# Choosing the experts of the first 256 tokens in a stage of its own

## The chip, the cores and the metric

The kernel runs on one core of a Trainium2 chip. The metric is device time in microseconds (us), the median of several runs. TensorE (PE in the profile) multiplies, VectorE (DVE) and ScalarE (ACT) work elementwise, GpSimd (POOL) does some subtractions and issues the gathers, SyncE (SP) issues most transfers.

## The reference

One decoder layer with three mixers (windowed attention, gated linear attention, attention into a memory) for 1024 prompt tokens and 8 x 4 sample tokens, and behind it a layer of 16384 one-neuron experts (PEER), which takes most of the time:

```python
q = (xb @ wq).reshape(P_BLOCK, P_HEADS, 2, half)          # 8 heads, 2 x 128
s1 = einsum('thd,nd->thn', q[:, :, 0], k1)                # 128 scores
s2 = einsum('thd,nd->thn', q[:, :, 1], k2)
v1, i1 = top_k(s1, 16); v2, i2 = top_k(s2, 16)
cand = v1[..., :, None] + v2[..., None, :]                # 256 sums
sc, sel = top_k(cand, 16)                                 # 16 experts a head
gate = softmax(sc)
hid = einsum('thkd,td->thk', u_tab[eidx], xb)
act = gelu(hid) * gate
out = einsum('thk,thkd->td', act, v_tab[eidx])
```

The window mixer adds a bias by distance (`rel_bias`) to its scores.

## The kernel before

All features lie across the 128 partitions, the 1056 tokens along the free axis. `project` multiplies the normed input with 19 weight pieces; each goes through one buffer `raw`: load (SP), round to float32r (ACT), remainder (DVE, semaphore `low`), three products (`exact_product`). The pieces come in the order of the list `pieces`: two feature pieces f, two of `bv` (b), f, b, b, the values' piece a, then f to the end. At its start GpSimd writes `skew`, the bias spread over 128 rows, to memory and reads it back shifted into `m.bias`.

The expert layer treats two groups of tokens differently.

*Tokens 0 to 255* (two tiles of 128, `GT = 2`): for each token's 128 chosen experts the rows of u and v are gathered from memory, one row per partition (`gather_rows`, an indirect DMA of 512 KB on GpSimd's queue, six buffers `ROWS`), and summed on VectorE (`row_job`): 512 jobs in the order of `row_jobs`, u for the hidden value, v for the output. A gather waits until the row sum six jobs back has freed its buffer.

*The other 800 tokens*: every expert is computed. The u table has 128 tiles of 128 experts. For each tile, PE does 48 matmuls of 400 columns, ACT takes the GELU and stores it (`kept`). A gate matrix in memory (`gates`) holds each token's gates, zero where an expert was not chosen, and the output stage multiplies the two and then with v.

The stages, in order:

1. `norm_and_split`: second norm, and the first 256 tokens turned into rows (`y_rows`, `n_rows`).
2. `choose_experts`, all 1056 tokens in 9 tiles. Its jobs are 16 query tiles "q" (256 and 2 x 400 columns) and table tiles "u", in turns: turn n holds query tile n + 1, then two or three table tiles, then the scores of query tile n. Each job is loaded (SP, two buffers), rounded (ACT, ring of three), and its remainder taken (GpSimd, `wq_low`). VectorE picks: for each head two halves of 16 best of 128 (even half, then odd half), and behind the odd half 16 best of 256 sums, the indices and the gates. The last five of 40 table tiles (`EARLY`) stand in the last turn, behind the last scores.
3. `build_gate_matrix`: 100 groups of 8 tokens in 25 blocks; a table tile in quarters beside each of the first 24 blocks (`BESIDE`).
4. `finish_hidden`: the other 64 table tiles, four PSUM bank pairs, and four row sums beside each, 256 in all.
5. `add_outputs`: 32 groups of the v table, and the other 256 row sums.

PE's wait ahead of a table tile in stage 2, and the score groups:

```python
if n and kind == "u":
    pe.wait_ge(gelu_done, 2 * n)
...
for g in range(3):
    u = 3 * n + g
    if u >= 2:
        pe.wait_ge(sc_kept, u - 1)
```

Of the kernel before, what the change touches and what calls it, by code (L numbers as in the profile page):

```python
# [13 lines left out]
P = 128  # L14
# [26 lines left out]
EARLY = 40  # L41
BESIDE = 24
GR = 4
ROWS = 6
ROWS_BESIDE = 4
# [152 lines left out]
def norm_and_split(nc, m, sem):  # L198
# [3 lines left out]
    with ExitStack() as ctx:  # L202
# [3 lines left out]
        squared, summed, rooted, inv, scaled, high, x_turned, n_turned = (  # L206
            sem(f"n2_{x}") for x in
            ("squared", "summed", "rooted", "inverted", "scaled", "high", "x_turned", "n_turned"))
# [7 lines left out]
        with nc.Block() as block:  # L216

            @block.scalar
            def _(act):
# [13 lines left out]
                act.wait_ge(x_turned, KT)  # L233
                act.wait_ge(n_turned, KT)
                for i in range(GT):
                    for rows, bank in ((m.y_rows[i], 4 + 2 * i), (m.n_rows[i], 2 * i)):
                        act.copy(rows, m.ps[:, bank:bank + 2, :].rearrange("p b (h c) -> p (b h) c", c=TG))

            @block.tensor
            def _(pe):  # L240
                for k in range(KT):
                    for i in range(GT):
                        mm = pe.transpose(m.ps[:, 4 + 2 * i + k // 4, k % 4 * P:k % 4 * P + P], m.x2[:, k, i * P:i * P + P], ident)
                    mm.then_inc(x_turned, 1)
# [7 lines left out]
                for k in range(KT):  # L252
                    pe.wait_ge(scaled, k + 1)
                    for i in range(GT):
                        mm = pe.transpose(m.ps[:, 2 * i + k // 4, k % 4 * P:k % 4 * P + P], full[:, k, i * P:i * P + P], ident)
                    mm.then_inc(n_turned, 1)
# [53 lines left out]
def project(nc, m, d, sem):  # L310
# [10 lines left out]
    with ExitStack() as ctx:  # L321
# [20 lines left out]
        with nc.Block() as block:  # L342
# [1117 lines left out]
def choose_experts(nc, m, d, sem):  # L1460
# [14 lines left out]
    jobs = [("q", 0)] + [job for turn in turns for job in turn]  # L1475
    with ExitStack() as ctx:
        def sb(name, shape, dt=F32):
            return ctx.enter_context(nc.sbuf_tensor(name, shape, dt))
# [5 lines left out]
        q = sb("pq", [P, 2, T])  # L1484
        sc = sb("psc", [P, AHEAD, NT, NK])
        top = sb("ptop", [P, 2, NT, TOPK])
        idx = sb("pidx", [P, 2, NT, TOPK], U32)
        idf = sb("pidf", [P, 2, NT, TOPK], BF16)
        picked = sb("ppicked", [P, 2 * NT, TOPK, TOPK], BF16)
        iota = sb("piota", [P, TOPK], BF16)  # L1490
        cand = m.spare[:, 0:NT * TOPK * TOPK].rearrange("p (t a b) -> p t a b", t=NT, a=TOPK)
        best = m.spare[:, 2304:2448].rearrange("p (t k) -> p t k", t=NT)
        expo = m.spare[:, 2448:2592].rearrange("p (t k) -> p t k", t=NT)
        pos = sb("ppos", [P, NT, TOPK], U32)
        half = sb("phalf", [P, 2, NT, TOPK], U32)
        halff = sb("phalff", [P, 2, NT, TOPK], BF16)
        tot = sb("ptot", [P, NT])
        w_loaded = [sem("wq_loaded0"), sem("wq_loaded1")]
        kept_stored = [sem("kept_stored0"), sem("kept_stored1")]
        w_high, w_low, keys_loaded, hidden, gelu_done = (  # L1500
            sem(f"wq_{x}") for x in ("high", "low", "keys_loaded", "hidden", "gelu"))
        projected, q_kept, scored, sc_kept, sc_used, seq, centred, expd = (
            sem(f"peer_{x}") for x in
            ("projected", "q_kept", "scored", "sc_kept", "sc_used", "seq", "centred", "expd"))
        with nc.Block() as block:
# [5 lines left out]
            def gate_sums(h, dve, step, after):  # L1511

                step(dve.tensor_reduce(tot[:], expo[:], AX, ALU.add))
                after(0)
                step(dve.reciprocal(tot[:], tot[:]))
                after(0)
                step(dve.tensor_tensor(m.gate[:, :, h * TOPK:h * TOPK + TOPK], expo[:],
                                       tot[:].unsqueeze(2).broadcast_to([P, NT, TOPK]), ALU.mult))
                after(0)

            @block.sync
            def _(sp):
                sp.dma_start(keys[:], d["keys"]).then_inc(keys_loaded, 16)
                for j, (kind, n) in enumerate(jobs):
                    if j >= 2:
                        sp.wait_ge(w_low, j - 1)
                    sp.dma_start(raw[:, j % 2], d["w_q" if kind == "q" else "u"][n]).then_inc(w_loaded[j % 2], 16)
# [3 lines left out]
            def _(pe):  # L1531
                def product(j):
# [6 lines left out]
                    if kind == "q":  # L1539
                        for k in range(KT):  # L1540
                            mm = exact_product(pe, m.ps[:, 0, 0:TG], [x[:, j % RING, k, :] for x in w],
                                               [x[:, k, :] for x in m.hs], k == 0, k == KT - 1)
                        mm.then_inc(projected, 1)
                    for c, (a, z) in enumerate(HALVES):
                        for k in range(KT):
                            mm = exact_product(pe, m.ps[:, (1 if kind == "q" else 3) + c, 0:DC],
                                               [x[:, j % RING, k, :] for x in w], [x[:, k, a:z] for x in m.hd],
                                               k == 0, k == KT - 1)
                        mm.then_inc(projected if kind == "q" else hidden, 1)

                def scores(n):
                    pe.wait_ge(q_kept, n + 1)
                    for g in range(3):
                        u = 3 * n + g
                        if u >= 2:
                            pe.wait_ge(sc_kept, u - 1)
                        for t in range(4 * g, min(4 * g + 4, NT)):
                            r = tile_rows(t)
                            mm = pe.matmul(m.ps[0:r, 6 + u % 2, (t % 4) * NK:(t % 4) * NK + NK],
                                           q[:, n % 2, t * P:t * P + r], keys[:, n % 2, :], start=True, stop=True)  # L1560
# [13 lines left out]
            def _(pool):  # L1574
                for j in range(len(jobs)):
                    pool.wait_ge(w_high, j + 1)
                    pool.tensor_tensor(w[1][:, j % RING], raw[:, j % 2], w[0][:, j % RING].bitcast(F32),  # L1577
                                       ALU.subtract).then_inc(w_low, 1)

            @block.scalar  # L1580
            def _(act):
                def round_weights(j):
# [3 lines left out]
                    if j >= RING:  # L1586
                        kind, n = jobs[j - RING]
                        if kind == "q":
                            act.wait_ge(projected, 3 * n + 3)
# [4 lines left out]
                def keep_hidden(e):  # L1594
                    if e >= 2:
                        act.wait_ge(kept_stored[e % 2], 16 * (e // 2))
                    for c, (a, z) in enumerate(HALVES):
                        act.wait_ge(hidden, 2 * e + c + 1)
                        act.activation(hid[:, e % 2, a:z], m.ps[:, 3 + c, 0:DC], ACT.Gelu).then_inc(gelu_done, 1)  # L1599
                    act.wait_ge(gelu_done, 2 * e + 2)  # L1600
                    act.dma_start(d["kept"][e], hid[:, e % 2]).then_inc(kept_stored[e % 2], 16)

                def keep_scores(n):
                    if n >= AHEAD:
                        act.wait_ge(sc_used, n - AHEAD + 1)
                    for g in range(3):
                        u = 3 * n + g
                        act.wait_ge(scored, u + 1)
                        r, k = (P, 4) if g < 2 else (T - TP, 1)
                        act.copy(sc[0:r, n % AHEAD, 4 * g:4 * g + k, :],  # L1610
                                 m.ps[0:r, 6 + u % 2, 0:k * NK].rearrange("p (t k) -> p t k", k=NK)).then_inc(sc_kept, 1)

                def keep_queries(n):
                    act.wait_ge(projected, 3 * n + 3)
                    if n >= 2:
                        act.wait_ge(scored, 3 * (n - 1))
                    act.copy(q[:, n % 2, 0:TG], m.ps[:, 0, 0:TG])
                    act.copy(q[:, n % 2, TG:T].rearrange("p (c t) -> p c t", c=2), m.ps[:, 1:3, 0:DC]).then_inc(q_kept, 1)
# [865 lines left out]
```

## Time and profile before

| what | value |
|---|---|
| median of 3 runs | 4345.15 us (4343.4 to 4349.7) |
| profiled execution: its time | 4344.95 us |
| profiled execution: span | 4343.2 us |
| PE busy, share of the span | 3913.2 us, 90% |
| DVE busy | 2575.6 us, 59% |
| ACT, POOL busy | 1203.1 us, 1049.0 us |
| mean granted PE clock | 0.939 |

"Busy" is the time in which an engine has an instruction under way; matmuls overlap, so a busy PE need not be at its peak. A wait is put down to the instruction whose end came last.

### The profile page before, as it was taken

Reading aid. Unit: us, or ns where it says so; the run is one execution under the profiler, and the core shown is the slowest. Engines: PE = TensorE matmul, PEld = TensorE weight load, DVE = VectorE, ACT = ScalarE, POOL = GpSimd, SP = SyncE. Lnnn points to the kernel's source line nnn. Section 1 sums busy time; section 2 is a strip of 40 time slices with the busy share of each in tenths; the row PEclk is TensorE's granted clock in tenths of the full one; section 3 lists DMA queues with packets and bytes.
Section 4 is the critical chain, followed back from the end, with each engine's and each line's share of the span. In section 5 each row is a group of like instructions: output and inputs, shape, how many; then the busy total and the mean of one; then the engine's idle time right before and its main releaser. Section 6 shows DMA issues by size and latency. Waiting matters only on the chain. (4 is left out here: it accounts for less than half of the span.)

```text
span 4343.2 us, 55276 instructions
## 1 busy us (share of the span) xinstructions
PE 3913.2 (90%) x21975; PEld 3699.0 (85%) x21975; DVE 2575.6 (59%) x4489; ACT 1203.1 (28%) x1885; POOL 1049.0 (24%) x713
## 2 busy tenths in 40 slices
PE   4799875659999969999989998999979999999998
PEld 3799554538888859999989998999979999999998
DVE  3100435352222158686977775666668888888886
ACT  2111424221111122222277772222212222222221
POOL 1000100000000022222156665665522222222221
PEclk8899777569999989999999999999989999999999
DMA  2301020011111012222134448999988888878885
GB/s 97 74 30 40 8 78 20 12 36 44 44 43 68 30 47 74 80 76 79 69 148 180 178 172 319 353 349 355 348 303 278 271 276 276 270 269 271 277 278 179
DMA packets 287365, 694.92 MB, mean 160 GB/s; under 512 B 22225, under 2 KB 133505, under 8 KB 283179
## 3 DMA queue, kind: packets, MB, share of 16 engines
q1 hardware_dynamic: 193171, 367.85, 25.4%
q0 software_dynamic: 75072, 271.23, 17.7%
q10 hardware_dynamic: 18912, 53.04, 3.1%
q8 instruction: 132, 2.16, 0.2%
q14 instruction: 78, 0.64, 0.0%
HBM read 578.38 MB, written 114.16 MB: 159 GB/s over the span
## 5 line engine op out<-in xcount | busy, mean ns | idle before, releaser
L76 PE MATMUL ps<-x_act_high,x_v_high 128*128 128x400 f32 x2048 | 706.6, 345 | 27.6 <-DVE x_v_low L2190 27.6
L77 PE MATMUL ps<-x_act_low,x_v_high 128*128 128x400 f32 x2048 | 704.0, 344 | 0.0
L78 PE MATMUL ps<-x_act_high,x_v_low 128*128 128x400 f32 x2048 | 702.7, 343 | 0.0
L1957 POOL DMA_INDIRECT rows<-in_v,row_of x256 | 243.1, 950 | 757.8 <-DVE xn L1986 725.8
L1957 POOL DMA_INDIRECT rows<-in_u_rows,row_of x256 | 327.1, 1278 | 369.5 <-DVE row_hid L1983 313.3
L76 PEld LDWEIGHTS ps<-x_act_high,x_v_high 128*128 128x128 f32 x2048 | 385.8, 188 | 28.9 <-issue 28.9
L2199 DVE TENSOR_TENSOR xn<-xn,ps 128x400 f32<-128x400 f32 x512 | 291.5, 569 | 175.1 <-PE ps L78 175.1
L77 PEld LDWEIGHTS ps<-x_act_low,x_v_high 128*128 128x128 f32 x2048 | 385.1, 188 | 0.0
L78 PEld LDWEIGHTS ps<-x_act_high,x_v_low 128*128 128x128 f32 x2048 | 384.9, 188 | 0.1
L76 PE MATMUL ps<-hd_high,h_u_high 128*128 128x400 f32 x1024 | 353.5, 345 | 13.7 <-DVE h_u_low L2062 13.7
L77 PE MATMUL ps<-hd_low,h_u_high 128*128 128x400 f32 x1024 | 352.0, 344 | 0.0
L78 PE MATMUL ps<-hd_high,h_u_low 128*128 128x400 f32 x1024 | 351.1, 343 | 0.0
L2152 ACT CAST x_act_high<-x_act_raw 128x800 fp32r<-128x800 f32 x128 | 110.3, 861 | 860.5 <-DVE x_act_raw L2179 860.2
L1986 DVE SCALAR_TENSOR_TENSOR xn<-rows,row_hid,xn 128x1024 f32<-128x1024 f32 x256 | 328.3, 1283 | 1.1 <-DMA rows<-in_v,row_of 1.1
L76 PE MATMUL ps<-hd_high,wq_high 128*128 128x400 f32 x896 | 309.6, 346 | 17.1 <-ACT kept_act L1599 17.1
L1811 POOL TENSOR_TENSOR gm_wgt<-gm_hot,gm_gate 128x768 f32<-128x768 bf16 x100 | 276.4, 2764 | 177.4 <-PE ps L1840 89.8
L77 PE MATMUL ps<-hd_low,wq_high 128*128 128x400 f32 x896 | 308.9, 345 | 0.0
L1983 DVE CUSTOM_DVE_ANT_1 rows<-rows,xn 128x1024 f32<-128x1024 f32 x256 | 305.3, 1220 | 5.7 <-DMA rows<-in_u_rows,row_of 5.5
L78 PE MATMUL ps<-hd_high,wq_low 128*128 128x400 f32 x896 | 307.6, 343 | 0.0
L76 PE MATMUL ps<-x_high_again,w_spare 128*128 128x352 f32 x768 | 269.5, 351 | 39.9 <-DVE x_low L1370 31.1
L78 PE MATMUL ps<-x_high_again,w_spare 128*128 128x352 f32 x768 | 250.1, 326 | 0.0
L1577 POOL TENSOR_TENSOR wq_low<-wq_raw,wq_high 128x1024 fp32r<-128x1024 f32 x56 | 138.9, 2482 | 458.0 <-ACT wq_high L1592 458.0
(345 smaller groups left out, 8007.0 us busy)
## 6 DMA issues: line engine op xcount, KB each, us to landing
x_v_raw<-in_v SPq DMA_DIRECT2D x128, 512.0 KB, 9.6
gates<-gm_out SPq DMA_DIRECT2D x25, 2048.0 KB, 7.2
x_g<-gates SPq DMA_DIRECT2D x32, 1600.0 KB, 10.1
x_act_raw<-kept SPq DMA_DIRECT2D x128, 400.0 KB, 5.0
h_u_raw<-in_u SPq DMA_DIRECT2D x64, 512.0 KB, 6.8
kept<-h_hid ACTq DMA_DIRECT2D x64, 400.0 KB, 6.8
wq_raw<-in_u SPq DMA_DIRECT2D x40, 512.0 KB, 3.4
kept<-kept_act ACTq DMA_DIRECT2D x40, 400.0 KB, 2.4
```

The source lines that it names most:

```text
L76: pe.matmul(out, w[0], x[0], start=first, stop=False)
L77: pe.matmul(out, w[0], x[1], start=False, stop=False)
L78: return pe.matmul(out, w[1], x[0], start=False, stop=last)
L1577: pool.tensor_tensor(w[1][:, j % RING], raw[:, j % 2], w[0][:, j % RING].bitcast(F32), ALU.subtract).then_inc(w_low, 1)
L1811: pool.tensor_tensor(wgt[:, q, 0:G8 - 2], hot2[:, q, :, 0:G8 - 2].rearrange("p n t -> p t n"), gate[:, cols].unsqueeze(2).broadcast_to([P, ...
L1957: pool.indirect_dma_start(m.rows[:, s % ROWS, :], None, src, bass.IndirectOffsetOnAxis(ap=m.row_of[:, t, k:k + 1], axis=0)).then_inc(r.loa ...
L1983: dve.tensor_tensor_reduce(row, row, m.n_rows[t], 1.0, 0.0, ALU.mult, ALU.add, hid[:, t, k:k + 1]).then_inc(r.used, 1)
L1986: dve.scalar_tensor_tensor(m.y_rows[t], row, hid[:, t, k:k + 1], m.y_rows[t], ALU.mult, ALU.add).then_inc(r.used, 1)
L2152: sc.copy(act_high[:, g % 2, i], act_raw[:, g % 2, i]).then_inc(act_highs, 1)
L2199: dve.tensor_tensor(dst, dst, m.ps[:, x % 8, 0:DC], ALU.add).then_inc(added, 1)
```

## The change

1. `choose_experts` is called twice, with a record `c` of what it works on. The first call takes tokens 0 to 255 (two tiles, 256 columns a query tile, 13 table tiles `US`), the second the other 800 (seven tiles, 90 table tiles `UD`). The query weights are loaded and rounded in both. The table tiles are spread evenly over turns 1 to 15; turn 16 is empty.
2. In the second call GpSimd issues row gathers between its remainders, 16 a turn (`ROWS_TURN`), VectorE does 16 row sums at the start and 16 after each half, and ACT takes the rows' GELU: 272 of the 512 jobs.
3. The gate matrix has 25 table tiles beside it. `finish_hidden` is gone. The output stage does the 240 row sums that are left.
4. The row jobs let table u run 40 ahead (`LEAD`) in place of 8; indices and gates have tiles of their own, and the gate matrix puts `hot1`, `wgt` and `hid` into the row buffers.
5. `y_rows` lie as 8 pieces of 128 in place of 4 of 256; the turned copies in `norm_and_split` are grouped by tile.
6. GpSimd waits for the tenth piece's remainder before it writes `skew`.

```diff
-EARLY = 40
-BESIDE = 24
+US = 13
+UD = 90
+BESIDE = 25
-ROWS_BESIDE = 4
+ROWS_TURN = 16
+LEAD = 40
...
                 pool.wait_ge(ready, 1)
+                pool.wait_ge(low, 10)
                 pool.dma_start(d["skew"], ext[:].unsqueeze(1).broadcast_to([8, P, EXT])).then_inc(skewed, 16)
...
-def choose_experts(nc, m, d, sem):
+def choose_experts(nc, m, d, sem, c, r):
...
-    for n in range(2, TURNS):
-        for _ in range(2 + n % 2):
+    for n in range(1, TURNS):
+        while e < c.count_u * n // (TURNS - 1):
             turns[n].append(("u", e))
             e += 1
-    turns[TURNS] = [("u", x) for x in range(e, EARLY)]
...
+    def upto(slot):
+        return c.rows * max(0, slot + 2)
...
+                    spans, h, bank = (c.chunks, c.h, 0) if kind == "q" else (HALVES, m.hd, 3)
+                    for i, (a, z) in enumerate(spans):
...
             @block.gpsimd
             def _(pool):
-                for j in range(len(jobs)):
+                def split(j):
                     pool.wait_ge(w_high, j + 1)
                     pool.tensor_tensor(w[1][:, j % RING], raw[:, j % 2], w[0][:, j % RING].bitcast(F32),
                                        ALU.subtract).then_inc(w_low, 1)
+
+                split(0)
+                j = 1
+                for n, turn in enumerate(turns):
+                    a, z = upto(n - 2), upto(n - 1)
+                    for i in range(len(turn)):
+                        split(j)
+                        j += 1
+                        gather_rows(pool, m, d, r, a + (z - a) * (i + 1) // len(turn))
+                    gather_rows(pool, m, d, r, z)
...
+                    if c.rows:
+                        row_gelus(act, m, r, upto(n - 3), upto(n - 2))
...
+                def row_jobs_of(slot):
+                    while r.done < upto(slot):
+                        row_job(dve, m, r)
...
+                row_jobs_of(-1)
...
+                        if s == 0:
+                            row_jobs_of(n)
...
+                    row_jobs_of(2 * h + 1)
                 dve.wait_ge(expd, HEADS)
                 gate_sums(HEADS - 1, dve, step, after)
+                if c.rows == 0:
+                    dve.scalar_tensor_tensor(m.row_of[:], c.e2, float(NK), c.e1, ALU.mult, ALU.add)
...
-    jobs = [("u", 0, k) for k in range(NK)] + [("u", 1, k) for k in range(8)]
-    for k in range(NK - 8):
-        jobs += [("v", 0, k), ("u", 1, k + 8)]
-    return jobs + [("v", 0, k) for k in range(NK - 8, NK)] + [("v", 1, k) for k in range(NK)]
+    jobs = [("u", 0, k) for k in range(NK)] + [("u", 1, k) for k in range(LEAD)]
+    for t in range(GT):
+        for k in range(NK):
+            jobs.append(("v", t, k))
+            n = k + LEAD
+            if t + 1 + n // NK < GT:
+                jobs.append(("u", t + 1 + n // NK, n % NK))
+    return jobs
...
-def gather_rows(pool, m, d, r, first, upto):
-
-    for s in range(first, min(upto, len(r.jobs))):
+def gather_rows(pool, m, d, r, upto):
+
+    while r.issued < upto:
+        s = r.issued
         kind, t, k = r.jobs[s]
         if s >= ROWS:
             pool.wait_ge(r.used, s - ROWS + 1)
...
-def finish_hidden(nc, m, d, sem, r):
...
+                    c.tag, c.h, c.chunks, c.tiles = "rowc", m.hs, [(0, TG)], list(range(GT))
+                    c.gate, c.first_u, c.count_u, c.rows = m.row_gate[:], 0, US, 0
+                    choose_experts(nc, m, d, sem, c, r)
...
+                c.tag, c.h, c.chunks, c.tiles = "densec", m.hd, HALVES, list(range(GT, NT))
+                c.e1, c.e2, c.gate, c.first_u, c.count_u, c.rows = m.e1, m.e2, m.gate, US, UD, ROWS_TURN
+                choose_experts(nc, m, d, sem, c, r)
                 if until == 9:
                     return m
                 build_gate_matrix(nc, m, d, sem)
-                r = row_sums(nc, m, sem)
-                finish_hidden(nc, m, d, sem, r)
             add_outputs(nc, m, d, sem, r)
```

## Rows read from the trace of the kernel before

**Rows 1.** Busy time by stage: from:to, length, engines, clock, DMA share, GB/s.

```profile
107.00:400.00 293.00, 265.63 (x1545) 254.26 (x1544) 27.59 (x24) 49.38 (x86) 10.29 (x17) 0.94 0.20 52
...
1554.00:2178.00 624.00, 581.30 (x3360) 566.60 (x3360) 466.35 (x1908) 157.85 (x240) 138.93 (x56) 0.99 0.22 74
2178.00:2612.00 434.00, 401.51 (x2773) 392.88 (x2773) 330.27 (x226) 336.38 (x495) 276.36 (x100) 0.98 0.46 173
2612.00:3188.00 576.00, 560.54 (x3072) 560.12 (x3072) 377.03 (x517) 122.94 (x193) 335.00 (x262) 0.99 0.95 344
3188.00:4343.20 1155.20, 1121.17 (x6144) 1119.85 (x6144) 955.53 (x1213) 232.26 (x257) 235.29 (x250) 0.98 0.79 266
```

**Rows 2.** Waits of PE beside the choice: total us, times, longest.

```profile
PE ps L76 <- ACT kept_act L1599: 17.1, 25, 0.7
PE ps L1559 <- ACT psc L1610: 12.8, 16, 0.8
```

**Rows 3.** Timeline of PE, end of the choice: start, us, [idle before].

```profile
2178.43 5.05 PE L1758 MATMUL ps<-const,rows 128*128 128x128 f32 x21 [4.08 <-PEq L1505]
```

**Rows 4.** Timeline of PE, start of finish_hidden.

```profile
2619.50 0.70 PE L76 MATMUL ps<-hd_high,h_u_high 128*128 128x400 f32 x1 [13.69 <-DVE h_u_low L2062]
...
2623.55 0.34 PE L76 MATMUL ps<-hd_high,h_u_high 128*128 128x400 f32 x1
```

**Rows 5.** DMA issues: count, median us from issue to landing.

```profile
rows<-in_u_rows,row_of POOLq DMA_INDIRECT x256, 7.0
...
skew<-ext POOLq DMA_DIRECT2D x1, 1536.0 KB, 34.1
```

**Rows 6.** Timelines of ACT and of PE in the first projection.

```profile
134.33 1.04 ACT L417 CAST w_high<-w_raw 128x1024 fp32r<-128x1024 f32 x1 [22.39 <-DMA w_raw<-in_w_f]
...
176.60 0.47 PE L76 MATMUL ps<-w_high,x_high 128*128 128x128 f32 x1 [4.58 <-DVE w_low L405]
```

**Rows 7.** Timeline of DVE: an even half, then an odd half of a choice.

```profile
1591.79 1.83 DVE L1660 MAX8 ptop<-psc 128x8 f32<-128x128 f32 x9 [37.30 <-ACT psc L1610]
...
1602.43 0.23 DVE L1682 CAST pidf<-pidx 128x144 bf16<-128x144 uint32 x1
...
2127.10 1.83 DVE L1660 MAX8 ptop<-psc 128x8 f32<-128x128 f32 x9 [5.69 <-ACT psc L1610]
...
2169.37 5.01 DVE L1711 TENSOR_REDUCE rows<-ppicked 128x144 f32<-128x2304 bf16 x2
```

**Rows 8.** Timelines of SP's queue and of PE, start of the choice.

```profile
1554.19 0.33 SPq L1523 DMA_DIRECT2D keys<-in_keys  x1
...
1561.84 0.58 PE L76 MATMUL ps<-hs_high,wq_high 128*128 128x256 f32 x1 [12.01 <-POOL wq_low L1577]
```

**Rows 9.** Timeline of ACT, GELUs of two successive table tiles.

```profile
2145.40 0.50 ACT L1599 ACTIVATE kept_act<-ps 128x400 f32<-128x400 f32 x1 [3.79 <-PE ps L78]
...
2155.06 0.50 ACT L1599 ACTIVATE kept_act<-ps 128x400 f32<-128x400 f32 x1 [3.79 <-PE ps L78]
```

**Rows 10.** Timeline of PE, scores of one half.

```profile
2123.63 1.95 PE L1559 MATMUL ps<-keys,pq 128*128 128x128 f32 x16
```

**Rows 11.** Timeline of POOL's gathers; tiles rows, wq_raw: ns min/median/max, first and last start.

```profile
2809.51 1.99 POOL L1957 DMA_INDIRECT rows<-in_u_rows,row_of  x1 [0.30 <-issue]
2811.80 0.94 POOL L1957 DMA_INDIRECT rows<-in_u_rows,row_of  x1 [0.30 <-issue]
...
L1983 DVE CUSTOM_DVE_ANT_1 rows<-rows,xn x256: 1210/1220/1261, 2621.0 to 3728.0; 128x1024 f32<-128x1024 f32 x128
...
L1685 DVE TENSOR_TENSOR rows<-ptop x72: 404/420/2635, 1617.3 to 2142.8; 128x256 f32<-128x256 f32 x64, 32x256 f32<-32x256 f32 x8
...
L1577 POOL TENSOR_TENSOR wq_low<-wq_raw,wq_high x56: 2341/2396/6753, 1559.4 to 2147.5; 128x1024 fp32r<-128x1024 f32 x56
```

**Rows 12.** Stores of gate blocks (tile gm_out); wait of PE in the output stage.

```profile
L1911 SPq DMA_DIRECT2D gates<-gm_out x25: 320/327/331, 2208.5 to 2606.9; - x25
...
PE ps L76 <- DVE x_v_low L2190: 27.6, 1, 27.6
```

More of the change, by code:

```diff
@@ L253, in _ @@
                     pe.wait_ge(scaled, k + 1)
-                    for i in range(GT):
-                        mm = pe.transpose(m.ps[:, 2 * i + k // 4, k % 4 * P:k % 4 * P + P], full[:, k, i * P:i * P + P], ident)
-                    mm.then_inc(n_turned, 1)
+                    for i in range(2):
+                        mm = turn(full, i, 2 * i, k)
+                mm.then_inc(n_turned, 1)
             @block.vector
@@ L1552, in scores @@
                     pe.wait_ge(q_kept, n + 1)
-                    for g in range(3):
-                        u = 3 * n + g
+                    for g, group in enumerate(groups):
+                        u = NG * n + g
                         if u >= 2:
                             pe.wait_ge(sc_kept, u - 1)
[L1557 to L1560, printed above, removed]
+                        for i, rows in group:
+                            mm = pe.matmul(m.ps[0:rows, 6 + u % 2, (i % 4) * NK:(i % 4) * NK + NK],
+                                           q[:, n % 2, i * P:i * P + rows], keys[:, n % 2, :], start=True, stop=True)
                         mm.then_inc(scored, 1)
@@ L1674, in _, with best16 @@
-                tiles = range(NT)
+                row_jobs_of(-1)
+                def best16(values, out, where):
+                    for i, rows in tiles:
+                        step(dve.max(out(i, rows, 0), values(i, rows)))
+                    for i, rows in tiles:
+                        after(nt - 1)
+                        step(dve.max_index(where(i, rows, 0), out(i, rows, 0), values(i, rows)))
+                    for i, rows in tiles:
+                        after(nt - 1)
+                        step(dve.match_replace(values(i, rows), out(i, rows, 0), values(i, rows), NEGK))
+                    for i, rows in tiles:
+                        after(nt - 1)
+                        step(dve.max(out(i, rows, 1), values(i, rows)))
+                    for i, rows in tiles:
+                        after(nt - 1)
+                        step(dve.max_index(where(i, rows, 1), out(i, rows, 1), values(i, rows)))
@@ L1687, in _ @@
+                    for i, rows in tiles:
+                        step(dve.tensor_tensor(cand[0:rows, i], top[0:rows, 0, i, :].unsqueeze(2).broadcast_to([rows, TOPK, TOPK]),
+                                               top[0:rows, 1, i, :].unsqueeze(1).broadcast_to([rows, TOPK, TOPK]), ALU.add))
                     after(0)
@@ L1900, in _ @@
                         gelu(n, 0)
-                for x in kept_stored:
-                    act.wait_ge(x, 16 * (BESIDE // 2))
+                n = TD // TBG
+                gelu(n - 1, 1)
+                keep(n - 1)
+                for i, x in enumerate(kept_stored):
+                    act.wait_ge(x, 16 * ((BESIDE + 1 - i) // 2))
             @block.sync
@@ L1973, in row_job @@
     kind, t, k = r.jobs[s]
-    row = m.rows[:, s % ROWS, :].rearrange("p (a c) -> p a c", c=TG)
+    sums = m.n_rows[t] if kind == "u" else m.y_rows[t]
+    row = m.rows[:, s % ROWS, :].rearrange("p (a c) -> p a c", c=sums.shape[-1])
     if s in r.first_v:
@@ L1982, in row_job @@
     if kind == "u":
-        dve.tensor_tensor_reduce(row, row, m.n_rows[t], 1.0, 0.0, ALU.mult, ALU.add,
-                                 hid[:, t, k:k + 1]).then_inc(r.used, 1)
-    else:
-        dve.scalar_tensor_tensor(m.y_rows[t], row, hid[:, t, k:k + 1], m.y_rows[t], ALU.mult,
-                                 ALU.add).then_inc(r.used, 1)
+        dve.tensor_tensor_reduce(row, row, sums, 1.0, 0.0, ALU.mult, ALU.add, hid[:, t, k:k + 1]).then_inc(r.used, 1)
+    else:
+        dve.scalar_tensor_tensor(sums, row, hid[:, t, k:k + 1], sums, ALU.mult, ALU.add).then_inc(r.used, 1)
```

273 lines of the change are left out of this document (98 added, 175 removed).

## The prediction

> **What bounds the kernel now.** I read the stage table first. From the choice of experts on, TensorE is busy 581 of 624 us beside the choice, 402 of 434 in the gate matrix, 561 of 576 in `finish_hidden` and 1121 of 1155 in the output stage [rows 1]. So PE sets the time in all four; VectorE (466 of 624 beside the choice) and the DMA engines (0.95 busy in `finish_hidden`) do not. One table tile is 48 matmuls of 400 columns; 64 of them fill 560.5 us of `finish_hidden`: 8.76 us each [rows 1].
>
> Then the rows on where PE stands still. Beside the choice it waits 17 us for a GELU (25 times) and 13 us for score copies (16 times) [rows 2]; between its last table tile and the transposes it rests 4.1 us, because five tiles run behind the last scores, beside VectorE's last choice [rows 3]. The stage change into `finish_hidden` costs 13.7 us [rows 4]. That is all there is to win here: the change makes no product fewer or narrower. The 16 query tiles keep their 72 matmuls each (24 in the new stage, 48 in the second), the 128 table tiles go 13 + 90 + 25 in place of 40 + 24 + 64. So the sum is one of idle time, gained and lost.
>
> **The change, part by part.**
>
> *Bias spread held back.* The second weight load waits 22.4 us beside the 34.1 us `skew` write [rows 5, 6], and the pieces behind it are loaded one by one through one buffer, so the values' products start at 176.6 [rows 6]. Freed, that load takes some 4 us; I follow the chain (load 4, round 1, split 1.2, the roundings in ScalarE's order behind the copies of the piece before) to 161: -16. The write now starts when the tenth piece is split and meets the load of the eleventh, when PE has one piece's products and more in hand; if that load is held up as the second was, I let PE wait 3 us and restart slowly, 5 in all (0 to 12). Net **-11** (-16 to -4).
>
> *Two choice stages in place of one.* At the end of the first, nothing is left in PE's order behind the last scores. VectorE does the odd half of a choice in 47.3 us for 9 tiles [rows 7]; two tiles take 10.5, some 2 more for small operations that do not shrink, 1.5 for gate sums and `row_of`, 0.6 until it starts. Then the start of a stage: 7.65 us from the first DMA issue to the first product [rows 8], 0.5 for the barrier, 1.5 slow clock: **+24** (21 to 28). The first stage is PE-bound otherwise (some 12 us a turn against 15 us of VectorE for two).
>
> *GELU waits.* Beside the choice a table tile that follows another must wait for its GELU, since there is one pair of PSUM banks: GELUs of successive tiles stand 9.66 us apart [rows 9], 0.92 over 8.74. Before, 25 tiles follow one; `finish_hidden` used four pairs and had no such wait. After: five in each of turns 1 to 15 of the second stage, 75. 50 x 0.92 = **+46** (42 to 47).
>
> *Scores.* The first eight score products (two PE instructions each) take 1.95 us [rows 10], 0.244 a product, and the third group waits 0.8 for a bank [rows 2]. With one or two groups in a stage that wait goes: 16 x 0.8 = **-13**.
>
> *Start of the second stage.* GpSimd now issues gathers in its queue between the weight splits. Turn 0 puts 16 of them in front of the third split. A gather takes 0.94 to 1.99 us and 0.3 between [rows 11]; from the seventh on each waits for a row sum six back, and a row needs some 7 us to land [rows 5]. The third split is then done 25 to 36 us after PE's start; PE wants it at 21. **+10** with the restart (4 to 16).
>
> *Gathers ahead of splits, the main question.* In turn n PE has a query tile and six table tiles. Its splits stand between 16 gathers; behind the fourth come gathers up to the ninth, and the seventh to ninth need buffers that VectorE frees only in its row sums after choice n-1. Choice n-1 starts about 0.6 us after PE's turn. For n odd it is an even half, 10.9 us for 9 tiles [rows 7], 8.5 for seven: the splits come in time. For n even it is an odd half: 47.3 x 7/9 = 36.8, end at 37.4. Then one row sum (1.22), three gathers (1.25 to 2.3 each) and the fifth split (2.4, up to 6.75 beside VectorE [rows 11]): 44.8 to 53.1. PE reaches that tile at 8.75 + 8.75 + 2 x 9.66 + 0.92 = 37.7. It stands 7 to 15 us; I take 11, the middle, since gathers and splits here fall into VectorE's bursts. After the 13.7 us gap before `finish_hidden` the first 12 matmuls take 4.05 us, 0.34 each [rows 4], against 0.182 later (8.76 / 48): the lower of the clock's two levels, worth 1.8 us; I add 2. Seven turns (2, 4, ... 14) x 13 = **+91** (50 to 120).
>
> What the row says of sharing: a GpSimd split takes 2.34 us at best and 6.75 at worst, a two-input VectorE sum 0.40 at best and 2.64 at worst [rows 11]. The Trainium skill (GPSIMD Engine Reference, section 1, Specifications) says that GpSimd's SBUF interfaces are shared with VectorE and contend with VectorE instructions that have two SBUF inputs; the trace agrees. Both row sums have two such inputs. By the uncontended durations the term is 7 x 9 = 63, by the longest 7 x 16.5 = 116.
>
> *End of the second stage.* All 90 tiles stand in turns 1 to 15, ahead of the last scores. Behind them: 0.6 + 36.8 us of choice, then 16 row sums (six at 1.22, ten paced by gathers and their landing: 18 to 35, I take 23), 0.9 gate sums, 1 to the transposes: 62, less the 4.1 of before: **+58** (52 to 70).
>
> *`finish_hidden` gone.* Its start, 13.7 and 1.8 of slow clock: **-15**. Its end, a wait of 27.6 us for the output stage's first loads [rows 12], stays: the gate matrix ends with stores of its own.
>
> *Gate matrix.* Blocks store 16.6 us apart (24 steps from 2208.5 to 2606.9 [rows 12]). The last, without a tile, takes at least GpSimd's 4 x 2.76 = 11.0 [rows 1] and at most 16.6; I take 13.5, so the tile adds 3 there and brings 8.76 from elsewhere: **-6** (-9 to -3).
>
> *The rest.* Prefetched rows are missing at the start of the output stage, and the stored rows are cut into 512-byte pieces: **+4** (0 to 8). Sixteen row sums fewer there buy nothing, PE being the bound. The turned copies in `norm_and_split` are the same four: 0.
>
> Sum: -11 + 24 + 46 - 13 + 10 + 91 + 58 - 15 - 6 + 4 = **+188**. The profiled execution took 4344.95 us (span 4343.2), the median of the runs is 4345.15, so 4345 + 188 = **4533 us**, 4.3% slower. With all terms at their low ends it is +119 (4464), at their high ends about +255 (4600).
>
> **The rivals.**
>
> *The gathers never hold PE.* If the odd half ends 11 us earlier, or if rounding runs far enough ahead, the +91 goes: 4533 - 91 = 4442. For it: VectorE's work per head is some 45 us of choice and 40 of row sums, against 134 us of PE. Against: the fifth split stands behind the ninth gather in one queue, whatever the averages.
>
> *GpSimd and VectorE hold each other up.* If every split beside row sums takes the 6.75 us of [rows 11], even turns lose 20 us in place of 13, and odd turns, where splits three to five fall into the burst, some 7: 7 x 7 + 8 x 7 = +105: 4638. For it: 1.99 against 0.94 for a gather [rows 11]; against: row sums come in bursts of some 25 us in 65.
>
> *Faster, other side.* Table tiles could run faster away from `finish_hidden`'s DMA traffic (0.95 against 0.22 beside the choice [rows 1]). 63 tiles move there. To end level each must save 188 / 63 = 3.0 us, so from a matmul pitch of 0.182 us down to 0.120; at half the pitch (4.4 us a tile saved) it would be 4533 - 63 x 4.4 = 4256. Against: 9.66 us from GELU to GELU beside the choice is already more than 8.76.
>
> **How the numbers follow.** Forecast (4464 to 4600) 0.72; gathers never hold PE 0.12; mutual hold-up 0.09; faster tiles 0.03; anything else 0.04. The time is the forecast's. The range goes from the first rival to just above the forecast's high end: 4440 to 4610; the second rival's price lies outside, as does the third's. A measurement of this kernel tells a change of 0.2% (9 us) from none. Every case but the third and part of "else" lies over 100 us above before: faster 0.04, same 0.02, slower 0.94.
>
> **What would show it.** In the profile after: PE waits for the split (`wq_low`) about once in every second turn of the second stage, 7 to 15 us each; GELU waits 75 times; one PE gap of about 62 us ahead of the transposes and one of about 23 between the choices; values' products at about 161. Wrong would be: splits that wait on rounding only; a last choice with PE busy beside it; table tiles off 8.76 us; VectorE late in odd turns too.

## The result, and the profile after

The changed kernel takes 4534.93 us (median of 4 runs, 4528.78 to 4537.02), the kernel before 4344.27 beside it: a ratio of 1.0435, 95% interval 1.0417 to 1.0453. Forecast were 4533 us, 4440 to 4610. The profiled execution has a span of 4535.2 us against 4343.2, 192 more.

Busy time by stage comes first: from:to, length, engines, clock, DMA share, GB/s. The rows are a stretch of the projections, the choice for 256 tokens, that for 800, the gate matrix, the output stage.

```profile
107.00:400.00 293.00, 276.38 (x1621) 264.99 (x1622) 28.83 (x25) 51.80 (x90) 10.29 (x17) 0.96 0.20 55
1543.00:1746.50 203.50, 170.62 (x1072) 169.51 (x1072) 134.35 (x510) 74.65 (x112) 73.29 (x31) 0.92 0.31 108
1746.50:2932.80 1186.30, 994.48 (x5312) 964.95 (x5312) 775.72 (x1997) 246.99 (x371) 614.68 (x377) 0.94 0.58 198
2932.80:3373.00 440.20, 410.56 (x2821) 402.09 (x2821) 329.27 (x226) 339.38 (x497) 276.25 (x100) 0.98 0.46 173
3373.00:4535.20 1162.20, 1120.28 (x6144) 1118.97 (x6144) 940.54 (x1173) 232.45 (x257) 224.13 (x240) 0.98 0.77 260
```

The choice began at 1554 in [rows 1] and begins at 1543: -11. The choice and `finish_hidden` took 624 + 576 = 1200 there, the two choice stages take 203.5 + 1186.3 = 1390: +190. The gate matrix is 6 longer, the output stage 7. In the second choice stage PE is busy 994 of 1186 us, VectorE 776: no engine is full, so waits make the length.

The waits of PE from 1543 to 2945 (total us, times, longest) answer [rows 2, 3]:

```profile
PE ps L78 <- POOL densec_wq_low L1591: 106.6, 9, 22.4
PE ps L1800 <- PEq L1524: 60.0, 1, 60.0
PE ps L78 <- ACT densec_kept_act L1623: 46.6, 68, 0.7
```

The waits for score copies (12.8 us in [rows 2]) are gone; those for a GELU went from 25 to 68; new are nine for the second stage's weight splits and one of 60 us at its end. PE's timeline places them (start, us, in brackets the idle time before):

```profile
1746.53 0.70 PE L78 MATMUL ps<-hd_high,densec_wq_high 128*128 128x400 f32 x1 [22.36 <-POOL densec_wq_low L1591]
1772.97 0.70 PE L78 MATMUL ps<-hd_high,densec_wq_high 128*128 128x400 f32 x1 [3.25 <-POOL densec_wq_low L1591]
1890.62 0.70 PE L78 MATMUL ps<-hd_high,densec_wq_high 128*128 128x400 f32 x1 [11.57 <-POOL densec_wq_low L1591]
...
2188.48 0.70 PE L78 MATMUL ps<-hd_high,densec_wq_high 128*128 128x400 f32 x1 [11.35 <-POOL densec_wq_low L1591]
...
2932.84 3.47 PE L1800 MATMUL ps<-const,e 128*128 128x128 f32 x14 [60.03 <-PEq L1524]
```

The boundary of the two choices costs 22.4 us, the start 3.3, then one gap stands in every second turn, some 148 us apart: seven, 10.4 to 12.4 us, 81 in all. GpSimd in the third of these turns, beside it:

```profile
2150.98 2.58 POOL L1591 TENSOR_TENSOR densec_wq_low<-densec_wq_raw,densec_wq_high 128x1024 fp32r<-128x1024 f32 x1 [5.65 <-ACT densec_wq_high L1616]
2180.70 1.69 POOL L2004 DMA_INDIRECT rows<-in_u_rows,row_of  x1 [27.15 <-DVE row_hid L2032]
2182.70 1.97 POOL L2004 DMA_INDIRECT rows<-in_u_rows,row_of  x1 [0.30 <-issue]
2184.97 0.94 POOL L2004 DMA_INDIRECT rows<-in_u_rows,row_of  x1 [0.30 <-issue]
2185.93 2.50 POOL L1591 TENSOR_TENSOR densec_wq_low<-densec_wq_raw,densec_wq_high 128x1024 fp32r<-128x1024 f32 x1
```

and VectorE:

```profile
2175.22 3.94 DVE L1750 TENSOR_REDUCE e<-densec_picked 128x112 f32<-128x1792 bf16 x2
2179.20 1.22 DVE L2032 CUSTOM_DVE_ANT_1 rows<-rows,xn 128x1024 f32<-128x1024 f32 x1
```

The choice ends at 2179.2, its first row sum frees a buffer at 2180.7, three gathers are issued, and only then comes the fifth split, on which PE has waited: its product starts at 2188.48. GpSimd had stood 27 us at a gather, with that split queued behind it.

The last choice, VectorE (its start, the first of 16 row sums, the last gate sum):

```profile
2873.39 1.45 DVE L1698 MAX8 densec_top<-densec_sc 128x8 f32<-128x128 f32 x7 [15.51 <-ACT densec_sc L1634]
...
2908.95 1.28 DVE L2034 SCALAR_TENSOR_TENSOR xn<-rows,row_hid,xn 128x1024 f32<-128x1024 f32 x1
...
2931.93 0.28 DVE L1536 TENSOR_TENSOR gate<-densec_expo,densec_tot 128x112 f32<-128x112 f32 x1
```

35.6 us of choice, 22.5 of row sums, 0.8 of gate sums; PE has nothing behind its last scores and rests all that time.

Rows of other views that answer to [rows 6, 9, 12]: ACT and PE in the first projection, the GELUs of two table tiles in a row, the stores of gate blocks, the output stage's wait.

```profile
117.00 1.05 ACT L428 CAST w_high<-w_raw 128x1024 fp32r<-128x1024 f32 x1 [4.85 <-DMA w_raw<-in_w_f]
...
158.82 0.47 PE L78 MATMUL ps<-w_high,x_high 128*128 128x128 f32 x1 [4.24 <-DVE w_low L416]
...
276.49 0.43 PE L78 MATMUL ps<-x_high,w_high 128*128 128x352 f32 x1 [3.68 <-DVE w_low L416]
...
1801.78 0.50 ACT L1623 ACTIVATE densec_kept_act<-ps 128x400 f32<-128x400 f32 x1 [3.85 <-PE ps L80]
...
1811.43 0.50 ACT L1623 ACTIVATE densec_kept_act<-ps 128x400 f32<-128x400 f32 x1 [3.79 <-PE ps L80]
...
L1953 SPq DMA_DIRECT2D gates<-gm_out x25: 320/327/331, 2962.8 to 3365.8; - x25
...
PE ps L78 <- DVE x_v_low L2155: 33.1, 1, 33.1
```

The second weight load is awaited 4.9 us in place of 22.4 and the values' products start at 158.8 in place of 176.6. The `skew` write now starts at 241.5 us, and behind it PE waits once for a later piece, 3.7 us at 276.5. The GELUs are still 9.65 us apart. Gate blocks store 16.8 us apart (16.6 before), and the output stage's first wait is 33.1 us (27.6).

### The profile page after: what moved, and what is told of

Read it like the earlier page. It is cut to its first block and busy times, and to the rows that moved or that the text cites. A ratio compares the mean times of both kernels' runs of the same rounds, so it can differ in the third digit from the quotient of the medians.

```text
span 4535.2 us, 55588 instructions
## 1 busy us (share of the span) xinstructions
PE 3945.8 (87%) x21975; PEld 3716.6 (82%) x21975; DVE 2626.1 (58%) x4531; ACT 1246.8 (27%) x1936; POOL 1251.9 (28%) x792
## 5 line engine op out<-in xcount | busy, mean ns | idle before, releaser
L78 PE MATMUL ps<-x_act_high,x_v_high 128*128 128x400 f32 x2048 | 706.2, 345 | 33.1 <-DVE x_v_low L2155 33.1
L78 PE MATMUL ps<-hd_high,densec_wq_high 128*128 128x400 f32 x1696 | 598.5, 353 | 154.2 <-POOL densec_wq_low L1591 106.6
L79 PE MATMUL ps<-hd_low,densec_wq_high 128*128 128x400 f32 x1696 | 593.0, 350 | 0.0
L80 PE MATMUL ps<-hd_high,densec_wq_low 128*128 128x400 f32 x1696 | 590.1, 348 | 0.0
L78 PEld LDWEIGHTS ps<-hd_high,densec_wq_high 128*128 128x128 f32 x1696 | 325.6, 192 | 181.4 <-POOL densec_wq_low L1591 112.4
L1591 POOL TENSOR_TENSOR densec_wq_low<-densec_wq_raw,densec_wq_high 128x1024 fp32r<-128x1024 f32 x106 | 274.1, 2586 | 288.9 <-ACT densec_wq_high L1616 287.9
L79 PEld LDWEIGHTS ps<-hd_low,densec_wq_high 128*128 128x128 f32 x1696 | 324.9, 192 | 0.1
L80 PEld LDWEIGHTS ps<-hd_high,densec_wq_low 128*128 128x128 f32 x1696 | 324.5, 191 | 0.1
L1850 POOL TENSOR_TENSOR rows<-gm_hot,gm_gate 128x768 f32<-128x768 bf16 x100 | 276.2, 2762 | 157.1 <-PE ps L1879 90.6
L78 PE MATMUL ps<-x_high_again,w_spare 128*128 128x352 f32 x768 | 270.2, 352 | 39.1 <-DVE x_low L1381 30.4
L1623 ACT ACTIVATE densec_kept_act<-ps 128x400 f32<-128x400 f32 x180 | 90.9, 505 | 598.4 <-PE ps L80 598.3
```

The costliest lines, as they stand in the source:

```text
L78: pe.matmul(out, w[0], x[0], start=first, stop=False)
L79: pe.matmul(out, w[0], x[1], start=False, stop=False)
L80: return pe.matmul(out, w[1], x[0], start=False, stop=last)
L1623: act.activation(hid[:, e % 2, a:z], m.ps[:, 3 + i, 0:DC], ACT.Gelu).then_inc(gelu_done, 1)
L1850: pool.tensor_tensor(wgt[:, q, 0:G8 - 2], hot2[:, q, :, 0:G8 - 2].rearrange("p n t -> p t n"), gate[:, cols].unsqueeze(2).broadcast_to([P, ...
```

## The experiments

All but one of the kernels are the changed kernel with an edit; the effects are differences to its 4534.93 us, beside the trace. Ratios stand against the kernel before, run beside them: it took 4342.3 us beside the gathers, the bank pairs, the end and the three edits together, and 4348.3 beside the other three. Four edits (the gathers, the bank pairs, the end, no row sums) act in the second choice stage; ahead of it only the bank pairs change anything, one GELU wait of 0.2 us. Yet that stage's first product stands at 1741.5 to 1742.8 with them and at 1746.5 in the changed kernel's trace. These 4 to 5 us of each difference are hardly the edit's, so what the second stage itself lost, from its first product to the transposes, is given too.

**Gathers behind the splits.** In the even turns no more than six gathers, those that need no row sum of the slot, go ahead of the last split:

```diff
-                        gather_rows(pool, m, d, r, a + (z - a) * (i + 1) // len(turn))
+                        to = a + (z - a) * (i + 1) // len(turn)
+                        if n % 2 == 0 and 2 <= n < TURNS and i + 1 < len(turn):
+                            to = min(to, a + ROWS)
+                        gather_rows(pool, m, d, r, to)
```

> In turns 2, 4, ... 14 of the second choice stage GpSimd issues no more than six gathers of the turn ahead of its last weight split, the rest behind it. Theory (the splits are late because they queue behind gathers that wait for row sums behind the odd half of a choice): the seven gaps of 10.4 to 12.4 us (81 us) and their slow restarts (7 x 2) go, and seven GELU waits of 0.7 come back: -81 - 14 + 5 = -90, so 4445 us. Rival A (GpSimd and VectorE hold each other up): the rows come later, the row sums of the odd slot run into the next turn, and splits of the odd turns come late in place of those of the even ones, about 4535 us. Rival B (rounding or loading of the weights is late): the gaps stay, 4535 us.

Measured: 4439.66 us, ratio 1.0221 (1.0200 to 1.0242): -95, of which 92 in the second stage (1094.7 us in place of 1186.3). PE's waits from 1500 to 2960:

```profile
PE ps L1803 <- PEq L1524: 60.6, 1, 60.6
PE ps L78 <- ACT densec_kept_act L1626: 51.4, 75, 0.7
PE ps L78 <- POOL densec_wq_low L1591: 24.9, 2, 21.6
```

Of nine waits for splits the boundary and the start are left; all seven gaps are gone, and the seven GELU waits that they had hidden are back (75). GpSimd in the third even turn:

```profile
2138.49 5.79 POOL L1591 TENSOR_TENSOR densec_wq_low<-densec_wq_raw,densec_wq_high 128x1024 fp32r<-128x1024 f32 x1 [7.24 <-ACT densec_wq_high L1619]
2148.15 2.39 POOL L1591 TENSOR_TENSOR densec_wq_low<-densec_wq_raw,densec_wq_high 128x1024 fp32r<-128x1024 f32 x1 [3.87 <-ACT densec_wq_high L1619]
2151.90 1.70 POOL L2007 DMA_INDIRECT rows<-in_u_rows,row_of  x1 [1.37 <-DVE row_hid L2035]
```

The splits follow the rounding by themselves, 9.7 us apart, which is PE's pace. Both rivals fall: the weights are rounded in time, and no odd turn is late. One split took 5.79 us, while a product of two inputs on VectorE took 4.11 us that takes 2.02 in the changed kernel at the same place, with no split beside it (first this run, then the changed kernel):

```profile
2142.05 4.11 DVE L1749 TENSOR_TENSOR densec_picked<-densec_picked,densec_idf 128x3584 bf16<-128x3584 bf16 x1
...
2173.16 2.02 DVE L1746 TENSOR_TENSOR densec_picked<-densec_picked,densec_idf 128x3584 bf16<-128x3584 bf16 x1
```

The Trainium skill (GPSIMD Engine Reference, section 1, Specifications) says that GpSimd shares its SBUF interfaces with VectorE and contends with VectorE instructions that have two SBUF inputs: the trace agrees, 5.79 us against 2.42 in the median and 4.11 against 2.02. Here it cost PE nothing.

**Two pairs of PSUM banks for table tiles.**

```diff
+    PAIRS = ((3, 4), (2, 5))
...
-                        pe.wait_ge(gelu_done, 2 * n)
-                    spans, h, bank = (c.chunks, c.h, 0) if kind == "q" else (HALVES, m.hd, 3)
+                        if n >= 2:
+                            pe.wait_ge(gelu_done, 2 * n - 2)
+                    spans, h, banks = (c.chunks, c.h, (0, 1)) if kind == "q" else (HALVES, m.hd, PAIRS[n % 2])
...
-                        act.activation(hid[:, e % 2, a:z], m.ps[:, 3 + i, 0:DC], ACT.Gelu).then_inc(gelu_done, 1)
+                        act.activation(hid[:, e % 2, a:z], m.ps[:, PAIRS[e % 2][i], 0:DC], ACT.Gelu).then_inc(gelu_done, 1)
```

> Table tiles use two pairs of PSUM banks by turns (3 and 4, 2 and 5), so that a tile waits for the GELU of the tile before the last. Theory (68 waits of 0.69 us, 46.6 in all, are on the path, except where a later wait for a split absorbs them): in the seven turns with a gap the two waits ahead of it are given back, 14 x 0.69 = 10, so -37, 4498 us, and the seven gaps of the even turns grow by about 1.4 us each. Rival A: all of it is gained, gaps unchanged, 4488 us. Rival B: ScalarE's order (GELU, store, rounding) is the real bound, TensorE waits for splits or roundings in place of the GELU, 4535 us.

Measured: 4483.77 us, ratio 1.0321 (1.0298 to 1.0345): -51, of which 47 in the second stage (1139.5 us in place of 1186.3). No wait for a GELU is left; the third even turn's gap:

```profile
2168.46 0.70 PE L78 MATMUL ps<-hd_high,densec_wq_high 128*128 128x400 f32 x1 [14.29 <-POOL densec_wq_low L1593]
```

This gap grew from 11.35 to 14.29 us, the other six by 1.86 to 1.88, 14.1 us in all: what is saved ahead of a gap is given back in it, as the theory said. Its size was too small: I had priced a wait at the 0.69 us of idle time shown (46.6 / 68), and it costs 0.92 in tile spacing (9.65 against 8.73 here). 68 x 0.92 - 14 = 48.5, against the 46.8 us that the second stage lost; 68 x 0.69 - 14 would be 33.

**The end filled.** Six of the 90 tiles go behind the last scores, where the gathers are capped as above:

```diff
-        while e < c.count_u * n // (TURNS - 1):
+        while e < (c.count_u - c.tail) * n // (TURNS - 1):
             turns[n].append(("u", e))
             e += 1
+    turns[TURNS] = [("u", x) for x in range(e, c.count_u)]
...
+                c.tail = 6
```

> Six of the second choice stage's 90 table tiles stand behind the last scores, where TensorE stood 60.0 us; in that last turn no more than six gathers go ahead of the last weight split. Theory (the stage's end is idle TensorE, and the even turns wait for splits that stand behind gathers waiting for row sums): six tiles of 8.75 us and 0.7 of GELU wait fill 57 us, the gap falls to 5 to 10, worth about -52; but turns 6 and 8 now have five tiles, so that the seventh gather stands already behind their third split, and their two gaps grow by about one tile (9.5 us each) from some 11.5 to some 21: -52 + 19 = -33, so 4502 us. Rival A (the even gaps do not come from the order of gathers and splits): turns 6 and 8 keep gaps of about 11.5, 4483 us. Rival B (the last choice is slowed by what runs beside it, or the stage waits for the last store): the gap stays above 25, 4520 us or more.

Measured: 4490.66 us, ratio 1.0341 (1.0318 to 1.0363): -44, of which 41 in the second stage.

```profile
2160.18 0.70 PE L78 MATMUL ps<-hd_high,densec_wq_high 128*128 128x400 f32 x1 [17.58 <-POOL densec_wq_low L1592]
2304.30 0.70 PE L78 MATMUL ps<-hd_high,densec_wq_high 128*128 128x400 f32 x1 [17.59 <-POOL densec_wq_low L1592]
...
2886.69 3.47 PE L1804 MATMUL ps<-const,e 128*128 128x128 f32 x14 [10.24 <-PEq L1525]
```

The end fell from 60.0 to 10.2 us. The gaps of turns 6 and 8, and only theirs, grew, by 6.2 and 5.2 us: the tiles per turn move the gap as the order of gathers and splits says. I had expected 9.5; but in a turn of six jobs the late split is the fourth, behind two late gathers and not three, so it also comes earlier. Rival A, with gaps as before, and rival B, with an end above 25 us, both fall.

**The bias spread alone, in the kernel before.**

```diff
                 pool.wait_ge(ready, 1)
+                pool.wait_ge(low, 10)
                 pool.dma_start(d["skew"], ext[:].unsqueeze(1).broadcast_to([8, P, EXT])).then_inc(skewed, 16)
```

> The kernel before with one edit of the change alone: the skew write of the bias spread is held back until ten pieces of the first projection's weights are split. Theory (the write held up the second weight load; freed, the products of the values start some 16 us earlier, and the write now meets a later load that TensorE has in hand): -11, 4333 us. Rival (what the projection gains is lost later: the heads' bias is late, or the later load makes TensorE wait as long): 0, 4344 us.

Measured: 4333.29 us, ratio 0.9966 (0.9953 to 0.9978): -15 by the medians, -10 to -20 by the interval. The values' products start at 157.2, 19 us earlier; the write costs PE 3.2 us at a later piece; and the choice's first product stands at 1547.86 in place of 1561.84 [rows 8], 14 us earlier. The gain stays.

**No row sums beside the choice.** All gathers and row sums stand in the output stage; nothing is left out:

```diff
-                if c.rows == 0:
+                if c.tag == "rowc":
...
-                c.e1, c.e2, c.gate, c.first_u, c.count_u, c.rows = m.e1, m.e2, m.gate, US, UD, ROWS_TURN
+                c.e1, c.e2, c.gate, c.first_u, c.count_u, c.rows = m.e1, m.e2, m.gate, US, UD, 0
```

The first hunk leaves the gathers' row numbers (`row_of`) to the first choice stage, as they were.

> The changed kernel with all its row sums and gathers in the output stage; the second choice stage issues none (nothing is left out). Theory: without gathers the seven gaps of the even turns (81 us) and their slow restarts (14) go, the first turn's late split (3 to 6) too, seven GELU waits come back (5), and the stage's end falls from 60 us by the 16 row sums (23) to about 37: the second stage is some 115 us shorter, 1194 to about 1080. The output stage then has 272 more row sums of 1.2 us: VectorE from 940 to 1266 us of busy time becomes its bound, so that it grows from 1162 to 1270 or more, about 4535 - 115 + 115 = 4535 us. Rival (the even gaps are not due to gathers and row sums): the gaps of 10 to 12 us stay, the second stage is longer than 1140 us, 4600 us.

Measured: 4610.15 us, ratio 1.0598 (1.0582 to 1.0615): 75 above the changed kernel. Its second choice stage and its output stage:

```profile
1741.80:2808.60 1066.80, 976.92 (x5312) 948.05 (x5313) 379.22 (x1504) 246.63 (x370) 275.56 (x106) 0.98 0.25 86
...
3249.00:4609.40 1360.40, 1198.35 (x6144) 1166.10 (x6144) 1235.41 (x1666) 233.35 (x258) 562.95 (x512) 0.93 0.92 327
```

The second choice is 119.5 us shorter (115 expected): no gap, none at its start, and an end of 37.5 us. So row sums and their gathers make all of these, and the rival falls, though the time lies nearer to its 4600 than to my 4535: the stage tells them apart, not the total. What I had wrong is the output stage, which grew by 198 us, not 115. VectorE is its bound, with 1235 us of work (I had counted 1266), but on top of it waits for rows:

```profile
L2034 DVE SCALAR_TENSOR_TENSOR xn<-rows,row_hid,xn 128x1024 f32<-128x1024 f32 x256 | 328.6, 1284 | 24.4 <-DMA rows<-in_v,row_of 22.1
L2032 DVE CUSTOM_DVE_ANT_1 rows<-rows,xn 128x1024 f32<-128x1024 f32 x256 | 309.5, 1221 | 55.5 <-DMA rows<-in_u_rows,row_of 55.4
```

These are 80 us idle ahead of row sums, 77.5 of it until a row had landed, with the DMA engines 0.92 busy; 34 us for the stage's first loads and 11 for PE make up the rest of the 1360. The rows took 6.8 and 6.2 us in the median from issue to landing (u and v), 6.0 and 6.1 in the changed kernel, so why VectorE waits for them is not shown. The 119.5 us that the row sums cost beside the choice in the changed kernel thus buy 198 in the output stage.

**All three edits together**, and one of the first stage's 13 tiles behind its last scores:

> All three together, six tiles in the last turn of the second choice stage, one of the first stage's 13 behind its last scores, gathers capped at six ahead of the last split in the even turns and in the last, two pairs of banks for table tiles. Theory (the terms add, once the gathers are out of the way no gap absorbs a saving): -52 for the second stage's end, -9 for the first's, -90 - 5 for the gathers, -47 for the GELU waits, together -203: 4332 us, just below the kernel before (4344). Rival (VectorE, with some 113 us of choice and row sums in every two turns against 122 of TensorE, becomes the bound or makes the splits late): gaps of 5 to 10 us in most pairs of turns, 4375 us or more.

Measured: 4336.25 us, ratio 0.9982 (0.9973 to 0.9992): -199, 196 of it in the boundary and the second stage. The terms as measured (gathers -97 with their restarts, GELU waits -63, end -50, boundary -9) make -219; two new gaps with their restarts (20) and 4 us more at the end take back 24. So the terms add, but the forecast of 4332 had none of these, and its closeness is in part luck. The rival's gaps stand behind two of the seven even turns. The first stage's boundary fell from 22.4 to 13.0 us. PE's gaps that are left in the second stage:

```profile
2117.68 0.70 PE L78 MATMUL ps<-hd_high,densec_wq_high 128*128 128x400 f32 x1 [7.63 <-POOL densec_wq_low L1594]
2246.05 0.70 PE L78 MATMUL ps<-hd_high,densec_wq_high 128*128 128x400 f32 x1 [8.75 <-POOL densec_wq_low L1594]
2729.03 3.47 PE L1806 MATMUL ps<-const,e 128*128 128x128 f32 x14 [14.26 <-PEq L1526]
```

and GpSimd ahead of the first:

```profile
2098.44 1.69 POOL L2010 DMA_INDIRECT rows<-in_u_rows,row_of  x1 [11.64 <-DVE row_hid L2038]
...
2114.95 2.67 POOL L1594 TENSOR_TENSOR densec_wq_low<-densec_wq_raw,densec_wq_high 128x1024 fp32r<-128x1024 f32 x1
```

Ten gathers behind the last split, from 2098.4 on, and the next turn's first split behind those: a turn of six jobs (52.5 us of products) is too short for some 37 us of choice, 16 of gathers and 3 of split.

**The same with another share of tiles.** Six tiles in each even turn, five in each odd one (six in the last), seven behind the last scores; the edit is shown against the kernel of the last run:

```diff
-        while e < (c.count_u - c.tail) * n // (TURNS - 1):
+        upper = (c.count_u - c.tail) * n // (TURNS - 1)
+        if c.rows:
+            upper = 6 * (n // 2) + (c.count_u - c.tail - 42) * ((n + 1) // 2) // HEADS
+        while e < upper:
...
-                c.tail = 6
+                c.tail = 7
```

> All of the three edits (tail, cap, two pairs of banks) with another share of tiles: six table tiles in each even turn of the second choice stage, five in each odd one (six in the last), seven behind the last scores; one behind the first stage's. Theory (the two gaps left, 7.6 and 8.8 us, stand behind the two even turns with five tiles, 52.5 us of products against some 60 of choice, row sums and landing, and so in front of the next turn's first split; and the end of 14.3 us is VectorE's, one tile too short): the two gaps and their restarts go (-20), the end falls to about 6 (-8): 4308 us, against 4344 before. Rival (odd turns of five tiles now make VectorE or the splits late in the turn that follows): gaps of 5 us or more in several turns, 4330 us or more.

Measured: 4309.45 us, ratio 0.9911 (0.9898 to 0.9925): 0.9% faster than the kernel before.

```profile
1733.37 0.70 PE L78 MATMUL ps<-hd_high,densec_wq_high 128*128 128x400 f32 x1 [13.43 <-POOL densec_wq_low L1597]
1759.19 0.70 PE L78 MATMUL ps<-hd_high,densec_wq_high 128*128 128x400 f32 x1 [3.20 <-POOL densec_wq_low L1597]
2703.19 3.47 PE L1809 MATMUL ps<-const,e 128*128 128x128 f32 x14 [5.09 <-PEq L1529]
```

Nothing else in the second stage waits for a split, and PE is busy 960.5 of its 970.2 us:

```profile
1733.00:2703.20 970.20, 960.53 (x5313) 954.62 (x5313) 777.23 (x1998) 249.88 (x373) 619.79 (x378) 0.99 0.70 242
```

VectorE has the same work there as in the changed kernel (777 against 776 us), in 216 us less.

## Why the prediction was right

| step | predicted | measured |
|---|---|---|
| bias spread | -11 | -10 at the choice's first product in this trace, -14 in that of the edit alone |
| two choice stages | +24 | gap 22.4 + slow restart 2.6 = +25 |
| GELU waits | +46 | 68 - 25 = 43 waits x 0.92 = +40 |
| scores | -13 | the 16 waits are gone, -12.8 |
| start of the second stage | +10 | gap 3.3 + restart 1.5 = +5 |
| gathers ahead of splits | +91 | 7 gaps, 81.0, + 7 restarts, 16.5 = +97 |
| end of the second stage | +58 | 60.0 - 4.1 = +56 |
| `finish_hidden` gone | -15 | -15, with its stage |
| gate matrix | -6 | stage +6.2, less the tile's 8.76 = -3 |
| the rest | +4 | output stage +7 |

The measured column, with the bias at -10, sums to +189 of the 192 by which the spans differ; the other 3 are not assigned. That the sum came within 2 us of the measured time is in part luck: single terms are off by up to 7 us, the GELU waits and the start too high, the gathers, the gate matrix and the output stage too low.

*The gathers* were the main question and came out by the step given: a late split in the even turns alone, behind the seventh to ninth gather. The gaps of 10.4 to 12.4 us lie about my middle of 11 between 7 and 15. The restart: behind the third gap, after 11.35 us in which PE did nothing, the first 12 matmuls stand 0.34 us apart (2188.48 to 2192.57), then 0.18. Stretches of this trace (layout as in [rows 1]) show the granted clock at 0.50 and then at 1.00, the lower and then the upper of its two levels:

```profile
2188.50:2192.50 4.00, 4.00 (x12) 4.00 (x13) 3.31 (x6) 0.00 (x0) 3.62 (x2) 0.50 0.72 235
2193.00:2200.00 7.00, 6.31 (x36) 6.00 (x34) 2.68 (x4) 1.62 (x3) 6.51 (x4) 1.00 0.71 226
```

That is 1.9 us, 2 predicted; behind the seven gaps 12 to 17 matmuls are slow, 1.9 to 2.7 us each, 16.5 in all. Taking the gathers out of the way gave 92 us of the second stage back, which is the gaps and restarts (97) less seven GELU waits (6), and moving the tiles per turn moved just the gaps that the step says. The rival "gathers never hold PE" failed because the order in one queue decides, not the averages; "faster tiles" because GELU follows GELU at the same 9.65 us. "GpSimd and VectorE hold each other up" failed as a cost to PE, since splits took 2.43 us in the median and at most 3.41, not 6.75. But it held for the other engine: row sums beside splits took up to 4.05 us, 35 of the 220 u-row sums in the second stage over 1.6, where [rows 11] has 1.26 at most; VectorE, 776 us busy of 1186, had room for it.

```profile
L1591 POOL TENSOR_TENSOR densec_wq_low<-densec_wq_raw,densec_wq_high x106: 2347/2426/3410, 1744.1 to 2844.3; 128x1024 fp32r<-128x1024 f32 x106
...
L2032 DVE CUSTOM_DVE_ANT_1 rows<-rows,xn x256: 1210/1224/4050, 1754.7 to 3731.3; 128x1024 f32<-128x1024 f32 x128
```

*The end* holds to 2 us: 35.6 + 22.5 + 0.8 us of VectorE against my 36.8 + 23 + 0.9.

*The GELU term* was 6 too high: the seven tiles behind a gap find their banks free, which I had not taken off. It stands in place of the gaps, so the two terms are not independent; the edit with two bank pairs shows the same exchange from the other side.

*The bias* came by both of its parts: the values' products 18 us earlier (16 predicted), and one wait of 3.7 us at a later piece (3 predicted).

*The start* was 5 too high: only 3.3 us of wait. *The output stage's* first wait was 5.5 us longer, and the whole stage 7; why, no run here isolates. Nor does one say why the profiled execution of the changed kernel begins its choice at 1552.05 (first product), where the other kernels with the bias edit begin at 1544.7 to 1549.4.

Three slips in the working changed nothing that the forecast rests on. Its low ends sum to +116 (4461 us), not +119. The longest way to the fifth split, from the figures given, ends at 52.3 us, not 53.1, which still makes a gap of 7 to 15. And the first rival's 4442 lies 97 us above before, not over 100.

## What to carry to other kernels

Where one queue carries both work that an engine waits for soon and work that waits for another engine, the order in the queue is the schedule, however idle the engines are on average (VectorE 0.65 busy here): issuing only what can go at once ahead of the urgent work took 92 us back. A stage that is cut in two has two ends; give each end some work that does not depend on the slow engine (six tiles behind the last scores filled 50 of 60 us). A change that costs 4.3% need not be a bad plan: with its stalls taken out, the same plan is 0.9% below the kernel before, 39 us, of which the bias edit alone gives 15. That it is the better plan is not shown: the kernel before was not given the second pair of banks, and its 25 GELU waits [rows 2] are worth some 23 us (25 x 0.92, an estimate), about what is left.

## What the runs showed of the hardware

A wait that the trace shows as 0.69 us of idle PE ahead of a PSUM bank costs 0.92 us in tile spacing (9.65 us against 8.73 with a second pair of banks). A fp32 split on GpSimd and VectorE work of two inputs slow each other: 2.4 us became 5.79, a product of 2.02 us became 4.11, a row sum of 1.22 became 4.05. Row sums cost more than VectorE's 1.2 us each where VectorE is the bound: with all 512 in the output stage it stood 80 us ahead of them (DMA engines 0.92 busy); what made the rows late is not shown.
